# Layer 1 of a two-layer decoder step: embedding projections inside the second layer norm, router and transposes by tiles of x

### Which function is being tuned?

```python
def trunk_layer(x, p, ...):
    ...
    mixed = jnp.concatenate([ssm_out, attn_out], axis=-1) @ w_out
    x = layer_norm(ALPHA * x + mixed, ln1_g, ln1_b)
    ple = jax.nn.sigmoid(x @ ple_w_gate) * (p @ ple_w_proj)   # 1024x1024 gate, 256x1024 projection
    x = layer_norm(ALPHA * x + channel_mixer(x) + ple, ln2_g, ln2_b)

def moe_swiglu(x, w_router, b_router, w_gate, w_up, w_down):
    logits = (x @ w_router).astype(F32) + b_router            # 1024x8
    top_vals, top_idx = lax.top_k(logits, TOP_K_EXPERTS)
    probs = jax.nn.softmax(top_vals, axis=-1)
    gates = jnp.sum(jax.nn.one_hot(top_idx, N_EXPERTS) * probs[..., None], axis=-2)
    for e in range(N_EXPERTS):
        y = y + gates[..., e:e + 1] * swiglu(x, w_gate[e], w_up[e], w_down[e])
```

### What was edited?

In layer 1 the eight projections are computed by `projection`, as in layer 0: two inside the norm, two behind its sums, one ahead of the rank products and three after the first gates. ScalarE copies each into a second `proj_out`. Their weights come by two DMAs of GpSimd's queue, instead of in the ring's gate loads (now 1024 columns instead of 1280). The router's products and the transposes of three of the five token tiles run as each tile of x is written; the gates use two pairs in turn. VectorE multiplies from `proj_out` instead of from PSUM. An order number of products in layer 0's first unit (`first_`) is changed too.

```diff
@@ -243,7 +243,8 @@
         HT = T // 2
         quads = lambda t: t.rearrange("p (i c) -> p i c", c=HT)
         TX = [quads(qkk[:, 4 * HT * i:4 * HT * (i + 1)]) for i in range(3)] + [quads(ph[:, 18032:18032 + 4 * HT])]
-        proj_out = ph[:, 0:KC * T].rearrange("p (k t) -> p k t", k=KC)
+        proj_out = [ph[:, at_:at_ + KC * T].rearrange("p (k t) -> p k t", k=KC) for at_ in (0, 7616)]
+        AUX = 12
         proj_w67 = ph[:, 18752:18752 + 512].rearrange("p (m c) -> p m c", m=2)
         TH = [quads(cf[:, 2304:2304 + 4 * HT]), quads(ph[:, 16944:16944 + 4 * HT]), None, quads(ph[:, 5984:5984 + 4 * HT])]
         pieces = lambda t: t.rearrange("p (i c) -> p i c", c=128)
@@ -355,7 +356,7 @@
             for name in READ_STEPS[kind_]:
                 n_r += 1
                 READ_AT[v_, name] = n_r
-            first_ = kind_ == "down" and i_ == 0
+            first_ = i_ == 0 and kind_ != "up"
             for n_, name in enumerate(("P1", "P2", "P6", "P7", "P5", "P4", "P3") if first_ else ("P1", "P6", "P2", "P7", "P5", "P4", "P3")):
                 PRODUCT_AT[v_, name] = 7 * v_ + n_ + 1
             if kind_ == "up" and i_ % 2:
...
@@ -694,8 +696,7 @@
                         pool.dma_start(yv[:, :, NC * t:NC * t + NC], Y[rows, :, NB:CW]).then_inc(y_out, 16)
                         if t < DT:
                             pool.dma_start(yv[:, :, SEQ + NB * t:SEQ + NB * t + NB], Y[rows, :, 0:NB]).then_inc(y_out, 16)
-                if l == 0:
-                    pool.dma_start(ring[:, 0:6, 1088:1344], io["w_ple_t"][0, 0:6, :, 1024:1280].rearrange("m p c -> p m c")).then_inc(proj_w_in, 16)
+                pool.dma_start(ring[:, 0:6, 1088:1344], io["w_ple_t"][l, 0:6, :, 1024:1280].rearrange("m p c -> p m c")).then_inc(proj_w_in, 16)
                 pool.wait_ge(y_out, 16 * 12 * 2 * (l + 1))
                 pool.dma_start(cat[:, 0:4, :], ydram.ap().rearrange("(k p) c -> p k c", p=128)).then_inc(y_in, 16)
 
@@ -734,8 +735,7 @@
                 pool.dma_start(pt_in_order, io["p_t"][l]).then_inc(pt_in, 16)
                 pool.wait_ge(pt_in, 16 * (l + 1))
                 emptied_by(("sl", 0), ("sl", 1))
-                if l == 0:
-                    pool.dma_start(proj_w67, io["w_ple_t"][0, 6:8, :, 1024:1280].rearrange("m p c -> p m c")).then_inc(proj_w_in, 16)
+                pool.dma_start(proj_w67, io["w_ple_t"][l, 6:8, :, 1024:1280].rearrange("m p c -> p m c")).then_inc(proj_w_in, 16)
                 for k in range(2):
                     nc.gpsimd.tensor_copy(by_chunk(pt[:, k, :]), by_step(pt_in_order[:, k, :]))
                 nc.gpsimd.tensor_copy(pt[:, :, SEQ:T], pt_in_order[:, :, SEQ:T]).then_inc(p_natural, 1)
@@ -1104,18 +1104,22 @@
                         pe.wait_ge(values_out, 2 * l + m + 1)
                         nc.tensor.transpose(bank(2 * s + 1)[:, 0:128], VT[m], ident).then_inc(filled[s], 1)
                 for s in range(4):
-                    c.n[s] = FRONT_USES[l][s] - 4 * l + uses_before(l, s)
-
-                def projection(m):
-
-                    p = pair[3 - m % 2]
-                    if m == 0:
-                        pe.wait_ge(p_natural, 1)
-                        pe.wait_ge(proj_w_in, 32)
-                    if m < 2:
-                        pe.wait_ge(emptied[3 - m], c.n[3 - m])
+                    c.n[s] = FRONT_USES[l][s] - PLE_USES[l][s] + uses_before(l, s)
+
+                def projection(i):
+
+                    m = i
+                    p = pair[2 if l and i > 3 else 3 - i % 2]
+                    if i == 0:
+                        pe.wait_ge(p_natural, l + 1)
+                        pe.wait_ge(proj_w_in, 32 * (l + 1))
+                    if i < 2:
+                        pe.wait_ge(emptied[3 - i], c.n[3 - i])
+                    elif l and i > 3:
+                        pe.wait_ge(aux_emptied, AUX + i)
+                        pe.wait_ge(xt_ready, 3)
                     else:
-                        pe.wait_ge(aux_emptied, m - 1)
+                        pe.wait_ge(aux_emptied, AUX * l + i - 1)
                     w = ring[:, m, 1088:1344] if m < 6 else proj_w67[:, m - 6, :]
                     for h in range(2):
                         for kc in range(2):
@@ -1231,25 +1235,35 @@
                     pe.wait_ge(aux_emptied, 12)
                     layer_norm(2)
                     continue
-                layer_norm(1 + 2 * l)
+                layer_norm(1 + 2 * l, projection)
+                projection(2)
+                projection(3)
                 if l == 1:
-                    pe.wait_ge(x_ready, KC * (2 + 2 * l))
-
                     all_empty()
-                    for tt in range(TT):
+                    pe.wait_ge(aux_emptied, AUX + 4)
+
+                    def natural(tt, kc):
                         rows = 128 if tt < 4 else NS
+                        return nc.tensor.transpose(pair[tt % 3][0:rows, 128 * kc:128 * kc + 128], x[:, kc, 128 * tt:128 * tt + rows], ident)
+
+                    for kc in range(KC):
+                        pe.wait_ge(x_ready, KC * (1 + 2 * l) + kc + 1)
+                        for tt in range(TT):
+                            rows = 128 if tt < 4 else NS
+                            last = mm(bank(6)[0:rows, NE * tt:NE * tt + NE], x[:, kc, 128 * tt:128 * tt + rows], wrt[:, kc, :],
+                                      start=(kc == 0 and tt == 0), stop=(kc == KC - 1), skip_group_check=True)
+                        if kc == KC - 1:
+                            last.then_inc(r_mm, 1)
+                        for tt in range(3):
+                            last = natural(tt, kc)
+                            if kc == KC - 1:
+                                last.then_inc(xt_mm, 1)
+                    for tt in (3, 4):
+                        pe.wait_ge(xt_ready, tt - 2)
                         for kc in range(KC):
-                            last = mm(bank(6)[0:rows, NE * tt:NE * tt + NE], x[:, kc, 128 * tt:128 * tt + rows], wrt[:, kc, :],
-                                      start=(kc == 0), stop=(kc == KC - 1))
-                    last.then_inc(r_mm, 1)
-                    for tt in range(TT):
-                        rows = 128 if tt < 4 else NS
-                        if tt >= 3:
-                            pe.wait_ge(xt_ready, tt - 2)
-                        for kc in range(KC):
-                            last = nc.tensor.transpose(pair[tt % 3][0:rows, 128 * kc:128 * kc + 128],
-                                                       x[:, kc, 128 * tt:128 * tt + rows], ident)
+                            last = natural(tt, kc)
                         last.then_inc(xt_mm, 1)
+                    projection(4)
                     pe.wait_ge(sel_ready, 1)
                     pe.wait_ge(one_set, 1)
                     for tt in range(TT):
@@ -1263,13 +1277,10 @@
                     last.then_inc(rank_mm, 1)
                     pe.wait_ge(xt_ready, TT)
 
-                pe.wait_ge(p_natural, l + 1)
                 for m in range(8):
-                    job(n + m, (2 * m) % 4, 128, range(KC), xr, norm=1 + 2 * l if m == 0 else None)
-                    s = (2 * m + 1) % 4
-                    begin(s)
-                    product(s, lambda kc: ring[:, (n + m) % RING, 1024 + 128 * kc:1152 + 128 * kc], range(2),
-                            lambda kc: pt[:, kc, :], T // 2)
+                    job(n + m, m % 2, 128, range(KC), xr)
+                    if m < 3:
+                        projection(5 + m)
                     if l == 1 and m == 0:
                         pe.wait_ge(rank_read, 1)
                 n += 8
@@ -1403,14 +1414,14 @@
 
                 act.wait_ge(filled[s], c.take(s))
 
-            def projection(m):
-                act.wait_ge(aux_filled, m + 1)
-                A(halves(proj_out[:, m, :]), even(3 - m % 2), ACT.Copy).then_inc(aux_emptied, 1)
+            def projection(i, l):
+                act.wait_ge(aux_filled, AUX * l + i + 1)
+                A(halves(proj_out[l][:, i, :]), even(2 if l and i > 3 else 3 - i % 2), ACT.Copy).then_inc(aux_emptied, 1)
 
             def layer_norm(k):
                 em, n = (last_emptied[0], 1) if k == 2 * L else (emptied[0], c.take(0))
-                if k == 1:
-                    projection(0)
+                if k in (1, 3):
+                    projection(0, k // 2)
                 if k < 2 * L:
                     c.take(1)
                 src = acc
...
@@ -1626,16 +1637,18 @@
                         rows = 128 if tt < 4 else NS
                         act.wait_ge(xt_mm, tt + 1)
                         A(xtok[0:rows, tt, :], pair[tt % 3][0:rows, :], ACT.Copy).then_inc(xt_ready, 1)
+                    projection(4, 1)
                     act.wait_ge(gdiff, 1)
                     A(rlog, rlog, ACT.Exp)
                     A(rsm[:, :, 1:2], rsm[:, :, 0:1], ACT.Exp).then_inc(gexp, 1)
                 for m in range(8):
-                    s = (2 * m) % 4
+                    s = m % 2
```

(39 more changed lines are left out.)

### Where does the old version spend its time?

The page is one execution under the profiler, slowest core; times in us unless marked ns, Lnnn a source line. Parts: engine busy times, 40 slices in busy tenths (PEclk is TensorE's granted clock), DMA queues, the critical chain, the costliest instruction groups (busy, mean ns, idle before and its releaser), DMA issues.

```text
span 2044.4 us, 29757 instructions
## 1 busy us (share of the span) xinstructions
PE 1882.9 (92%) x11026; PEld 1578.4 (77%) x11026; DVE 905.8 (44%) x2255; ACT 410.6 (20%) x817; POOL 232.6 (11%) x415
## 2 busy tenths in 40 slices
PE   6999998899998999998989988799999999999964
PEld 4787664678877888876876655688999999999963
DVE  5895993555566564357548863431000000000015
ACT  5212434321100000104113432401010010101113
POOL 1133320102331000000231000020000000000110
PEclk7999998999998999999899999699999999999986
DMA  4546441325442222232345212044677787788851
GB/s 175 149 79 180 125 121 32 112 64 189 124 125 90 70 96 83 63 93 63 69 103 167 69 37 98 37 159 135 220 245 238 259 272 254 253 302 287 293 193 44
DMA packets 96960, 294.82 MB, mean 144 GB/s; under 512 B 22454, under 2 KB 25238, under 8 KB 96642
## 3 DMA queue, kind: packets, MB, share of 16 engines
q1 hardware_dynamic: 73394, 222.83, 32.8%
q0 software_dynamic: 23440, 70.22, 11.9%
HBM read 265.45 MB, written 37.77 MB: 148 GB/s over the span
## 4 chain that ended last, share of the span: by engine, by line
PE 73%; DVE 12%; ACT 4%; issue 2%; DMA 1%; POOL 0%; DVEq 0%; POOLq 0%; ACTq 0%; SPq 0%
PE pair L1352 26%; PE pair L1159 22%; PE pair L836 11%; PE pair L1050 2%; PE pair L858 2%; DVE phase L2000 1%; DVE cst L1999 1%; PE pair L1018 1%; ACT phase L1546 1%; PE pair L893 1%; ACT x_res L1437 1%; PE pair L1010 1%; DVE phase L2058 1%; PE pair L1242 1%; PE pair L1344 1%
## 5 line engine op out<-in xcount | busy, mean ns | idle before, releaser
L1352 PE MATMUL pair<-phase,ring 128*128 128x136 f32 (+5 forms) x4224 | 539.7, 290 | 8.6 <-issue 7.9
L1352 PEld LDWEIGHTS pair<-phase,ring 128*128 128x128 f32 x4224 | 536.7, 191 | 10.8 <-issue 10.3
L836 PE MATMUL pair<-x_res,ring 128*128 128x272 f32 (+2 forms) x1152 | 287.0, 408 | 16.0 <-ACT x_res L1441 9.8
L836 PEld LDWEIGHTS pair<-x_res,ring 128*128 128x128 f32 x1152 | 224.2, 197 | 73.9 <-issue 21.0
L2510 DVE TENSOR_TENSOR phase<-sg,pair 128x136 f32<-128x136 f32 (+5 forms) x88 | 27.2, 309 | 362.7 <-ACT sg L1668 362.7
L1159 PE MATMUL pair<-phase,ring 128*128 128x272 f32 x560 | 141.5, 397 | 10.5 <-DVE acc L2278 8.8
L1159 PEld LDWEIGHTS pair<-phase,ring 128*128 128x128 f32 x560 | 106.9, 192 | 34.4 <-issue 12.5
L1159 PE MATMUL pair<-x_res,ring 128*128 128x272 f32 x416 | 105.0, 394 | 3.5 <-ACT x_res L1437 2.8
L1159 PEld LDWEIGHTS pair<-x_res,ring 128*128 128x128 f32 x416 | 78.5, 190 | 21.8 <-ACT x_res L1437 3.4
L1668 ACT ACTIVATE sg<-pair 128x136 f32<-128x136 f32 (+5 forms) x88 | 25.9, 295 | 327.5 <-PE pair L1352 327.5
L2513 DVE COPY phase<-pair 128x272 f32<-128x272 f32 (+5 forms) x32 | 15.0, 468 | 170.4 <-PE pair L1352 170.4
(11 more groups left out here) (456 smaller groups left out, 2523.9 us busy)
## 6 DMA issues: line engine op xcount, KB each, us to landing
ring<-w_gu_t SPq DMA_DIRECT2D x220, 512.0 KB, 4.2
ring<-w_dn_t SPq DMA_DIRECT2D x64, 704.0 KB, 5.7
ring<-w_in_t SPq DMA_DIRECT2D x28, 512.0 KB, 4.3
phase<-page_stage POOLq DMA_DIRECT2D x6, 2048.0 KB, 12.2
ring<-w_out_t SPq DMA_DIRECT2D x48, 256.0 KB, 2.6
ring<-w_dn_t SPq DMA_DIRECT2D x16, 512.0 KB, 3.5
ring<-w_ple_t SPq DMA_DIRECT2D x8, 640.0 KB, 6.1
gathered_x<-cst POOLq DMA_DIRECT2D x9, 512.0 KB, 9.7
```

The lines of the kernel that those rows point to most:

```text
L836: last = mm(pair[s][0:rows, 512 * half:512 * half + b - a], w(kc), rhs(kc)[:, a:b], start=(i == 0), stop=(i == len(kcs) - 1))
L1352: last = mm(pair[s][:, 512 * j:512 * j + CAPS[e]], w[:, 128 * kc:128 * kc + 128], src[:, kc, :], start=(kc == 0), stop=(kc == kn_ - 1))
```

### How long did it take before?

| | |
|---|---|
| median of 3 runs | 2041.81 us (2040.86 to 2043.56) |
| the profiled execution's own time | 2045.98 us |
| its span | 2044.4 us |
| PE busy | 1882.9 us (92%) |
| DVE busy | 905.8 us (44%) |
| ACT busy | 410.6 us (20%) |
| POOL busy | 232.6 us (11%) |
| PE's share of the chain that ended last | 73% |
| DVE's share of it | 12% |

### What happened to the run time?

Run time stayed within half a per cent, down by 0.45%.

| | before | after |
|---|---|---|
| median, 14 runs each | 2045.38 us (2039.52 to 2050.80) | 2035.95 us (2028.95 to 2041.73) |
| ratio, 95% interval | | 0.9955 (0.9941 to 0.9968) |
| the profiled execution's span | 2044.4 us | 2031.9 us |
| PE busy in it | 1882.9 us | 1881.5 us |

The kernel is faster by about 9 us (6.5 to 12.1 by the interval). TensorE does the same work; what shrinks is the part of the span in which it is not busy, from 161.5 to 150.4 us.

What follows compares the result with a forecast made beforehand. TensorE was taken to set the end in layer 1 from the second norm to the experts. Rank products 4 us sooner, gates 10 us less, 0.6 back: 13 us, said as 12, giving 2029.5 us, range 2023.5 to 2035.5.

Steps and rivals of the forecast that it cites:

- The router starts 5.7 us sooner: Layer 1, second norm: with layer 0's 18.3 us from first projection to first product on x, the router starts near 1293.7.
- Eight tiles of router products and transposes take 17 us: Layer 1's router loop: about 13 us at full clock, about 20 at half; 17 taken for eight tiles.
- 16 transposes behind them 2.4: Behind the router loop in layer 1: after a copy wait of about 1 us, 16 transposes take 2.4 us.
- The price behind both: Layer 1's router loop and the transposes behind it: one transpose was priced at 0.15 us from the rows.
- the forecast's half-clock case: Layer 1's router loop: eight tiles at half clock, 0.185 us an instruction, would cost about 20 us.
- The gates' stretch loses five projections of 2.0 us: Layer 1's gates: five projections leave the stretch, making it 10 us shorter.
- The last sigmoid is exposed, 0.6 us: End of layer 1's gates: the last sigmoid is no longer covered, which gives back 0.6 us.
- The sum is 13 us less, 12 with some lost to queueing ahead of this stretch: Whole kernel: the terms in layer 1 save 13 us; some may go to queueing in the front, so 12.
- The range ended at 2035.5 us: Whole kernel time: 2029.5 us predicted, range 2023.5 to 2035.5; faster by over 0.2% with 0.90.
- The way to no gain: Late weights or embeddings hold TensorE 12 us or more, time about 2044 us; within 0.2% 0.07, slower 0.03.

### Why was the prediction right in direction and too large?

The main cause of the gain is the embedding projections in the norm's gaps. Before, eight projections stood between the gates on the path that sets the end. After, five of them are gone from there, and the gates' stretch is 9.2 us shorter in the traces (75.1 to 66.0). One of the five moved ahead of the rank products, where it costs 1.9 us. Four lie around the norm's sums and cost nothing in all: the first takes 2.1 us ahead of them and moves them 1.2 us later, but the variance products behind it then run at full clock, 7.35 us instead of 9.28. All four kernels traced with projections there took 7.35 us for these products, and both without took 9.28. With the projections moved and the router in its old order, the router starts 32.9 us after the output projection's last 64 products begin, 0.5 sooner than before.

The kernel with the projections moved and the router left in its old order took 0.9974 of the time before (0.9958 to 0.9990), 5.3 us less; the kernel with the router by tiles of x alone took 1.0007 (0.9996 to 1.0017). In the traces the tiles alone made the stretch from the output projection to the experts 3.0 us longer. On top of the projections they make it 1.2 us shorter, or 2.9 without the first gate's clock, which happened to be full in the kernel without the tiles (7.4 us instead of 9.1). By the times they add 3.9 us, but the two intervals overlap, so the size of this part stays open.

Point by point:

- *The router starts 5.7 us sooner, read from layer 0, which had this form of norm already.* Right: 27.64 us from the start of the output projection's last 64 products to the router, foreseen and measured. From the first projection to the router it is 18.3 us, as in layer 0.
- *Eight tiles of router products and transposes take 17 us, and 16 transposes behind them 2.4.* This step failed. The tiles took 18.3 us: the clock fell to half in the second tile and stayed there, where the forecast had taken a value between full clock (13) and half (20). The 16 transposes took 3.67. Together these cost 2.6 us of the forecast. The price behind both was 0.15 us for a transpose at either clock, the mean of 40 that had begun at half clock and ended at full. In the changed kernel a transpose at half clock took 0.28 us in the loop and 0.23 behind it; with two wide products added to each tile, at full clock, it took 0.11 and 0.12. By its own prices the forecast's half-clock case is 18.4 us, not the 20 it names; by the measured ones, 1.72 and 0.83 us a tile, it is 20.4, and the loop stayed below because its first tile and part of its second ran at full clock.
- *The gates' stretch loses five projections of 2.0 us.* A projection is 1.83 us when it stands in a row with others (2.0 is its length with the overlap of its neighbours counted twice), so 9.2 us instead of 10; this term was 0.85 us too large.
- *The last sigmoid is exposed, 0.6 us.* Right: the tail behind the gates is 0.6 us longer.
- *The sum is 13 us less, 12 with some lost to queueing ahead of this stretch.* The terms add up to 13.4; less the 2.6 and 0.85 that is the 10.0 us that the traces show for this stretch. The forecast time was 12.3 us below the one before; by the times the change is 9.2.
- *The range ended at 2035.5 us*, and the time is 2035.95. The forecast was taken from a time before of 2041.81, the median of three runs; over 14 runs it is 2045.38. With that start, 12.3 us less would be 2033.1. So of the miss of 6.5 us, 3.6 are the start and 2.9 the terms above.
- *The way to no gain, weights or embeddings that come late on GpSimd's queue.* Not seen: the first projection starts 0.41 us after the product ahead of it, released by VectorE's add and not by a transfer, as in layer 0.

On the clock: TensorE was busy 18.29 of 18.30 us in the loop of 8-column products and 128-column transposes, and the mean granted clock was 0.57, with 0.50 (1.2 GHz) from the third tile to its end. The Trainium skill's page "TensorE: Matmul & The Clock Gate", section "Why this matters for your kernels", advises keeping TensorE continuously busy to get to the full clock. This trace doesn't agree: the loop had no gap and lost the full clock with which it began. At full clock its eight tiles would have taken an estimated 10.3 us, from the kernel with two products of 272 columns added to each tile, whose clock was 1.00; measured were 18.3.

### What carries over to other kernels?

Work that depends on nothing in flight is worth most in the gaps of a norm: here four projections there cost no time in all, and the products behind the first two ran at full clock, which they had not before. An early start of a loop is worth what the loop then runs at: before forecasting it, look at the granted clock of the same narrow products where they already run, and carry that clock into whatever follows them. Take the price of an instruction from rows at one clock, not from a mean over two. And where runs of one kernel spread by 10 us, don't set a range from the median of three.

### What did the runs show of the hardware?

The clock differs between executions of the same instructions, and the time goes with it. In 23 runs of the kernel before, the fastest (2037.62 us) had a mean granted clock of 0.960 and the slowest (2050.63) one of 0.953. The 64 products of line 893 in layer 1's start, which no kernel here changes, took 10.76 us in the trace before and 6.72 in the changed kernel's:

```profile
977.44 6.72 PE L893 MATMUL pair<-phase 64*16 64x128 f32 x64 [2.39 <-DVE mark L1879]
```

With the projections alone and with the tiles alone they took 6.72 us, with the wide products 10.64. That is 4 us with no part in the change. From the start of layer 0's first products on x to the second unit's, the six kernels took between 16.0 and 19.1 us (16.1 before, 17.5 in the changed kernel). The highest and one of the lowest have layer 0 as before, so the altered order number there shows no effect. The 4.0 us less and the 1.4 more come near the 2.5 us between the two spans outside layer 1's stretch.

The clock rose while TensorE ran nothing but transposes: before, the 40 transposes behind the router began at half clock and ended at full. Two windows of the kernel before, both inside that row of transposes:

```profile
1315.00:1316.00 1.00, 1.00 (x7) 1.00 (x6) 0.93 (x14) 0.00 (x0) 0.00 (x0) 0.50 0.00 0
...
1318.00:1319.00 1.00, 1.00 (x11) 1.00 (x10) 0.00 (x0) 1.00 (x2) 0.00 (x0) 1.00 0.00 0
```

In the kernel with the projections alone the mean clock over the same 40 was 0.75. The Trainium skill's page "TensorE: Matmul & The Clock Gate", section "Part 4: PE-mode transpose", says that the full clock doesn't engage in transpose mode; here, with transposes issued as `nc.tensor.transpose`, it did, so the measurement decides.

In the changed kernel 24 of the 40 transposes are in the loop; the 16 behind it stayed at 0.50, and the clock rose with the projection after them, so the rank products ran at full clock (3.8 us). With the tiles alone, where no projection stands behind the 16, the rank products ran at 0.50 and took 7.0 us.
